# Splitting each expert weight load in two and refilling its up part before its down part

## The chip, the cores and the metric

The kernel runs on one core of a Trainium2 chip. The metric is the device time of one execution in microseconds (us), the median over several executions. In what follows a kilobyte (KB) is 1024 bytes, as in the profile's list of transfers; MB and GB/s are decimal, as in its rates.

## The reference

The program is a chain of two transformer blocks on 256 tokens of width 1024, all in 32-bit floats. The first block has two layers: attention mixers, then a dense feed-forward network in layer 0 and a mixture of experts in layer 1. The second block has two more layers, each with two feed-forward networks and a mixer. Only the mixture of experts is touched here:

```python
def _swiglu(x, w1, w3, w2):
    return (jax.nn.silu(x @ w1) * (x @ w3)) @ w2
...
    logits = (xt @ w_router).astype(jnp.float32)
    top_v, top_e = lax.top_k(logits, TOP_K)
    gates = jax.nn.softmax(top_v, axis=-1)
...
    def run(args):
        xb, e = args
        return _swiglu(xb, w1[e], w3[e], w2[e])
```

There are 8 experts with a hidden width of 3584, and every token goes to 2 of them. Each expert has three matrices: `w1` and `w3` (1024 x 3584, the up products) and `w2` (3584 x 1024, the down product).

## The kernel before

**The pieces.** The host lays the experts' weights out in pieces of 128 hidden columns, 28 pieces to an expert and 224 in all. A piece has one row of 12 KB for each of the 128 partitions: the first 8 KB of a row hold the piece's share of `w1` and `w3` (the up part, `EXPERT_UP` words), the last 4 KB that of `w2` (the down part). The pieces stream through a buffer in on-chip memory with seven places (`expert_unit(q)`, line 426; `ROUND` is 7), so an expert is four rounds of seven.

**The loads.** SyncE issues all of them (lines 512 to 526). The first seven pieces have static addresses and wait for the buffers of the stage before (line 513, `unit_used`). The other 217 go through `load_round` (line 516): for each place q it waits until TensorE has finished the down products of the piece that lay there before (line 518, semaphore `expert_used`, one increment for each finished piece), then issues one transfer of 1536 KB (line 519). A finished transfer adds 16 to the place's own semaphore `expert_loaded[q]`. After the last one SyncE waits for all 224 pieces to be used (line 526) and goes on to the weights of the next network. SyncE has nothing else in its queue during this stage.

**The products.** TensorE runs `expert_rounds` (line 806). It works one piece ahead: the up products of piece q come first, then the down products of piece q-1, so that ScalarE (line 1427, silu) and VectorE (line 1848, the gate product) have time between them. Before the up products it waits for the piece (line 812); after them it increments `moe["hidden"]` (line 815); before the down products it waits for the gate product (line 819), and after them it increments `expert_used` (line 820). In the form that runs here the tokens of an expert are gathered into 80 slots first (line 803), the up products are line 828 and the down products line 838, and at the end of an expert the result is turned and scattered back (lines 845, 850 and 858).

```python
up(q).then_inc(moe["hidden"].sem, 1)
...
pe.wait_ge(*moe["gated"].by(e, ROUND * g + q))
down(q - 1).then_inc(expert_used, 1)
```

The order on TensorE is therefore up 0, up 1, down 0, up 2, down 1, and so on to up 6, down 5, down 6 in each round.

Of the kernel before, what the change touches and what calls it, by code (L numbers as in the profile page):

```python
# [15 lines left out]
P = 128  # L16
# [44 lines left out]
EXPERT_UNIT = 3 * KT * P  # L61
EXPERT_UP = 2 * KT * P
ROUND = 7
EXPERT_UNITS = EXPERT_FF // P
ROUNDS = EXPERT_UNITS // ROUND
# [147 lines left out]
def build(nc, a, out):  # L213

    with ExitStack() as ctx:
# [17 lines left out]
        def view(kb, words, pattern=None, **sizes):  # L233
            v = arena[:, int(kb * 256):int(kb * 256) + words]
            return v.rearrange(pattern, **sizes) if pattern else v
# [16 lines left out]
        hidden = view(64, 2 * FFN_STEPS * SEQ, "p (n t) -> p n t", n=2 * FFN_STEPS)  # L252
# [103 lines left out]
        def new(name):  # L356
            return ctx.enter_context(nc.semaphore(name))
# [26 lines left out]
        moe = Signals(new, "expert_", hidden=EXPERT_UNITS, silu=EXPERT_UNITS, gated=EXPERT_UNITS, taken=4)  # L384
        expert_loaded = [new(f"expert_unit{q}_loaded") for q in range(ROUND)]
# [40 lines left out]
        def expert_unit(q):  # L426

            at = (2 * (MOE_START % SLOTS) + q) % (2 * SLOTS) * EXPERT_UNIT
            return ring[:, at:at + EXPERT_UNIT]
# [39 lines left out]
        @block.sync  # L469
        def _(sp):  # L470
            def load(c, turns, source, words=GEMM):

                if not (isinstance(turns, int) and c + SLOTS * turns < SLOTS):
                    sp.wait_ge(unit_used, c - SLOTS + 1 + SLOTS * turns)
                base = (c % SLOTS) * UNIT
                sp.dma_start(ring[:, base:base + words], source).then_inc(loaded[c % SLOTS], 16)

            def load_ffn(name, n, c0, turns):

                for u in range(FFN_STEPS):  # L480
                    load(c0 + u, turns, a[name + "_up"][(n * FFN_STEPS + u) * P:(n * FFN_STEPS + u + 1) * P, :])
                for d in range(DOWN_UNITS):
                    words = 2 * D * min(2, FFN_STEPS - 2 * d)
                    load(c0 + FFN_STEPS + d, turns, a[name + "_down"][(n * DOWN_UNITS + d) * P:(n * DOWN_UNITS + d + 1) * P, 0:words], words)

            for i in range(KT // 2):
                for place, name, words in ((arena, "xT", 2 * SEQ), (ring, "first_wide", 2 * 512)):
                    last = i == KT // 2 - 1 and name == "first_wide"
                    sp.dma_start(place[:, i * words:(i + 1) * words], a[name][0:P, i * words:(i + 1) * words]).then_inc(loaded[0] if last else x_loaded[i], 16)
            narrow = {1: ("latent1", KT * (LATENT - 512)), 8: ("w_uq", 3 * 768), 9: ("w_ukv", 2 * D), MIX1: ("ple_proj", 2 * D)}  # L490
            c = 0
            for l in range(LAYERS):
                wide = 0
                for u in range(MIX1 + PLE):
                    if c == 0:
                        wide += 1
                    elif u in narrow:
                        name, words = narrow[u]
                        load(c, 0, a[name][l * P:(l + 1) * P, :], words)
                    else:  # L500
                        load(c, 0, a["first_wide"][(l * 18 + wide) * P:(l * 18 + wide + 1) * P, :])
                        wide += 1
                    c += 1
                    if c == 2:

                        sp.wait_ge(start_loaded, 16 * START_LOADS)
                    if c == SLOTS:
                        sp.dma_start(x_rows[:], a["x_rows"][:, :]).then_inc(start_loaded, 16)
                if l == 0:
                    load_ffn("dense", 0, c, 0)  # L510
                    c += FFN_UNITS
            for q in range(ROUND):
                sp.wait_ge(unit_used, MOE_START - SLOTS + 1 + q // 2)
                sp.dma_start(expert_unit(q), a["experts"][q * P:(q + 1) * P, :]).then_inc(expert_loaded[q], 16)
            def load_round(e, g):

                for q in range(ROUND):
                    sp.wait_ge(expert_used, ROUND * (ROUNDS * e + g) + q - ROUND + 1)
                    sp.dma_start(expert_unit(q), a["experts"][bass.ds((e * EXPERT_UNITS + ROUND * g + q) * P, P), :]).then_inc(expert_loaded[q], 16)

            with sp.Fori(1, ROUNDS) as g:
                load_round(0, g)
            with sp.Fori(1, EXPERTS) as e:
                with sp.Fori(0, ROUNDS) as g:
                    load_round(e, g)
            sp.wait_ge(expert_used, EXPERTS * EXPERT_UNITS)
            for l in range(LAYERS):
                turns = l * (LAYER2 // SLOTS)
                load_ffn("ffn1", l, BLOCK2, turns)

                for view_, name in ((wsT, "spatial_w"), (bs, "spatial_b")):
                    sp.dma_start(view_, a[name][bass.ds(l * P, P), :].rearrange("p (g t) -> p g t", g=A_GROUPS)).then_inc(s["params"].sem, 16)
                wide = 0
                for u in range(MIX2):
                    c = BLOCK2 + FFN_UNITS + u
                    if u == 3:
                        load(c, turns, a["swa_kv"][bass.ds(l * P, P), :], KT * 256)
                    else:
                        load(c, turns, a["second_wide"][bass.ds((l * (MIX2 - 1) + wide) * P, P), :])
                        wide += 1  # L540
                load_ffn("ffn2", l, FFN2_START, turns)
            sp.wait_ge(*s["mix"].by(LAYERS - 1))
            sp.dma_start(last_row, a["final_norm"][:, :]).then_inc(once["row_loaded"].sem, 16)
            for h in range(HALVES):
                sp.wait_ge(*once["g"].by(0, h + 1))
                sp.dma_start(out[h * P:(h + 1) * P, :], xn[:, h]).then_inc(once["stored"].sem, 16)
            sp.wait_ge(*once["stored"].by(0))
# [73 lines left out]
        def _(pe):  # L621
# [185 lines left out]
            def expert_rounds(e, up, down, ready=None):  # L807

                with pe.Fori(0, ROUNDS) as g:
                    for q in range(ROUND + 1):  # L810
                        if q < ROUND:
                            pe.wait_ge(expert_loaded[q], 16 * (ROUNDS * e + g + 1))
                            if q == 0 and ready is not None:
                                pe.wait_ge(*ready.by(e))
                            up(q).then_inc(moe["hidden"].sem, 1)
                        if q == 1:
                            pe.wait_ge(*route["cleared"].by(e))
                        if q > 0:
                            pe.wait_ge(*moe["gated"].by(e, ROUND * g + q))
                            down(q - 1).then_inc(expert_used, 1)  # L820
# [88 lines left out]
            for l in range(LAYERS):  # L909
# [132 lines left out]
                for i in range(MAPS1 + 3):  # L1042
# [10 lines left out]
                    if i < MAPS1:  # L1053
                        pe.wait_ge(*banks_free(f"scores{i}", l))
                        for m in range(2):
                            if i < PAIRS1:
                                q, k = qT[0:MLA_QK, 2 * i + m, :], kT[0:MLA_QK, 2 * i + m, :]
                            else:
                                q, k = dqT[64 * m:64 * m + 64, i - PAIRS1, :], dkT[64 * m:64 * m + 64, i - PAIRS1, :]
# [106 lines left out]
                if l == 0:  # L1166
                    assert c == DENSE_START
                    pe.wait_ge(*f["ple_sig"].by(l, 1))
                    network(DENSE, c, 0, finish=lambda: turn_end(0))
                    c += FFN_UNITS  # L1170
                else:
                    assert c == MOE_START
                    pe.wait_ge(*once["slotted"].by(0))
                    pe.wait_ge(*f["ple_sig"].by(l))
                    most = pe.value_load(busiest[0:1, 0:1], min_val=0, max_val=SEQ)

                    with pe.If(most <= CAP):
                        with pe.Fori(0, EXPERTS) as e:
                            gather(e)
                            expert_rounds(e, chosen_up, chosen_down, route["columns"])  # L1180
                            expert_result(e)
                    with pe.Else():
                        with pe.Fori(0, EXPERTS) as e:
                            expert_rounds(e, whole_up, whole_down)
# [1482 lines left out]
```

## Time and profile before

| | |
|---|---|
| median of 3 executions | 3140.93 us (3140.9 to 3141.87) |
| the profiled execution, its own time | 3137.98 us |
| its span in the trace | 3136.2 us |
| TensorE (PE) matmul busy | 3082.6 us, 98% of the span |
| VectorE (DVE) busy | 1326.2 us, 42% |
| ScalarE (ACT) busy | 442.7 us, 14% |
| expert weight transfers | 224 of 1536 KB, median 14.3 us from issue to landing |

The span is the time from the first to the last recorded instruction; 1.8 us of the profiled execution lie outside it. An engine's busy time is the sum over its instructions; PEld is TensorE's loading of weights into its array, which overlaps the matmuls. The DMA share of a stretch is the mean busy share of the core's 16 DMA engines; it can come out a little over 1, as neighbouring packets overlap. A packet is one contiguous run moved by one DMA engine. Expert work fills the time from about 859 to about 1677 us of the span.

### The profile page before, as it was taken

To read this page: it belongs to the slowest core of one execution; us is meant where nothing else is said; L and a number is where in the kernel's file an instruction comes from. 1 tells how busy PE (TensorE), PEld (TensorE's weight loads), DVE (VectorE), ACT (ScalarE), POOL (GpSimd) and SP (SyncE) were. 2 spreads that over 40 slices of the span, in tenths; PEclk is the share of its full clock that TensorE was granted. 3 is DMA by queue.
4 is the path that set the end of the run, shared out by engine and by line. 5 is a ranking of instruction groups with operands and counts; after the bars stand their busy time and mean duration, and the time that the engine had idled before them with its cause. 6 is when DMAs were issued, how large, how long until landed. Compare 5 with 4: busy or idle time off the path is not lost.

```text
span 3136.2 us, 79616 instructions
## 1 busy us (share of the span) xinstructions
PE 3082.6 (98%) x36280; PEld 2625.8 (84%) x36280; DVE 1326.2 (42%) x2657; ACT 442.7 (14%) x1076; POOL 53.7 (2%) x86
## 2 busy tenths in 40 slices
PE   9999999999999999999998999999999999999998
PEld 6686894978599999999998967898995976999894
DVE  2252566543201110111013665754566565654465
ACT  1250000042111111111111001111100001111100
POOL 0000000000000000000000000000000000000000
PEclk9999999999999999999999999999999999999999
DMA  7434443532499999999996444333444444434442
GB/s 258 145 113 162 162 161 145 187 131 105 201 398 423 426 426 426 426 426 426 426 426 275 169 174 176 141 145 145 168 180 151 176 165 159 179 135 160 152 172 87
DMA packets 63096, 714.14 MB, mean 228 GB/s; under 512 B 7569, under 2 KB 9233, under 8 KB 11889
## 3 DMA queue, kind: packets, MB, share of 16 engines
q1 hardware_dynamic: 59328, 703.62, 57.0%
q0 software_dynamic: 1008, 5.93, 0.5%
q10 hardware_dynamic: 2624, 2.65, 0.4%
q8 instruction: 102, 1.67, 0.2%
q14 instruction: 34, 0.27, 0.0%
HBM read 709.29 MB, written 1.05 MB: 226 GB/s over the span
## 4 chain that ended last, share of the span: by engine, by line
PE 92%; DMA 4%; DVE 2%; ACT 1%; issue 1%; POOL 0%; SPq 0%; POOLq 0%; DVEq 0%; ACTq 0%
PE psum L637 50%; PE psum L828 13%; PE psum L758 10%; PE psum L838 7%; PE psum L894 5%; DMA weight_ring<-in_experts 4%; PE psum L1235 1%; PE psum L858 1%; PE psum L803 1%; PE psum L675 1%; PE psum L671 1%; PE psum L965 1%; PE psum L670 0%; POOL statistics L559 0%; PE psum L1209 0%
## 5 line engine op out<-in xcount | busy, mean ns | idle before, releaser
L637 PE MATMUL psum<-arena,weight_ring 128*128 128x128 f32 (+1 forms) x6752 | 939.1, 300 | 4.8 <-issue 2.9
L637 PEld LDWEIGHTS psum<-arena,weight_ring 128*128 128x128 f32 x6752 | 882.6, 193 | 48.5 <-issue 10.8
L828 PE MATMUL psum<-arena,weight_ring 128*64 128x80 f32 x14336 | 534.7, 233 | 9.0 <-ACT arena L1437 6.3
L828 PEld LDWEIGHTS psum<-arena,weight_ring 128*64 128x64 f32 x14336 | 513.1, 137 | 13.3 <-ACT arena L1437 7.6
L637 PE MATMUL psum<-weight_ring,arena 128*128 128x128 f32 (+4 forms) x3264 | 494.8, 310 | 2.7 <-DVE arena L2042 2.7
L637 PEld LDWEIGHTS psum<-weight_ring,arena 128*128 128x128 f32 x3264 | 431.9, 192 | 55.0 <-issue 34.2
L1848 DVE TENSOR_TENSOR arena<-arena,psum 128x80 f32<-128x80 f32 x224 | 53.3, 238 | 692.8 <-ACT arena L1427 692.8
L838 PE MATMUL psum<-arena,weight_ring 128*64 128x80 f32 x7168 | 284.8, 233 | 2.8 <-issue 2.8
L838 PEld LDWEIGHTS psum<-arena,weight_ring 128*64 128x64 f32 x7168 | 266.2, 137 | 3.0 <-issue 3.0
L894 PE MATMUL psum<-weight_ring,arena 128*128 128x512 f32 x384 | 167.0, 593 | 0.0
L894 PEld LDWEIGHTS psum<-weight_ring,arena 128*128 128x128 f32 x384 | 72.4, 191 | 86.0 <-issue 85.9
L1427 ACT ACTIVATE arena<-psum 128x80 f32<-128x80 f32 x224 | 53.1, 237 | 643.7 <-PE psum L828 643.7
L637 PE MATMUL psum<-arena 128*128 128x128 f32 (+3 forms) x1072 | 135.8, 279 | 0.0
L758 PE MATMUL psum<-weight_ring,arena 128*128 128x512 f32 x270 | 135.5, 593 | 0.0
L1737 DVE TENSOR_TENSOR weight_ring<-weight_ring,psum 128x256 f32<-128x256 f32 x50 | 21.1, 421 | 259.6 <-ACT weight_ring L1414 259.6
L637 PEld LDWEIGHTS psum<-arena 128*128 128x128 f32 (+1 forms) x1072 | 126.4, 186 | 2.1 <-issue 1.0
L758 PE MATMUL psum<-weight_ring 128*128 128x512 f32 x260 | 125.5, 593 | 0.0
L758 PEld LDWEIGHTS psum<-weight_ring 128*128 128x128 f32 x260 | 49.6, 191 | 62.0 <-issue 62.0
L758 PEld LDWEIGHTS psum<-weight_ring,arena 128*128 128x128 f32 x270 | 50.8, 191 | 60.1 <-issue 60.1
L637 PE MATMUL psum<-weight_ring 128*128 128x128 f32 x800 | 97.5, 276 | 0.0
L637 PEld LDWEIGHTS psum<-weight_ring 128*128 128x128 f32 x800 | 93.4, 192 | 0.0
L758 PE MATMUL psum<-arena,weight_ring 128*128 128x512 f32 x180 | 86.3, 593 | 0.0
(279 smaller groups left out, 2324.9 us busy)
## 6 DMA issues: line engine op xcount, KB each, us to landing
weight_ring<-in_experts SPq DMA_DIRECT2D x224, 1536.0 KB, 14.3
weight_ring<-in_ffn_up SPq DMA_DIRECT2D x44, 2048.0 KB, 7.7
weight_ring<-in_second_wide SPq DMA_DIRECT2D x42, 2048.0 KB, 7.8
weight_ring<-in_first_wide SPq DMA_DIRECT2D x35, 2048.0 KB, 8.7
weight_ring<-in_ffn_down SPq DMA_DIRECT2D x20, 2048.0 KB, 7.7
weight_ring<-in_dense_up SPq DMA_DIRECT2D x11, 2048.0 KB, 8.0
weight_ring<-in_dense_down SPq DMA_DIRECT2D x5, 2048.0 KB, 7.9
weight_ring<-in_ffn_down SPq DMA_DIRECT2D x4, 1024.0 KB, 5.3
```

What stands on the lines that cost most here:

```text
L637: m = pe.matmul(o, lhs, rhs, start=i == 0, stop=i == len(terms) - 1)
L671: return pe.matmul(o[:, P:MAP], q[:, P:SEQ], k, start=True, stop=True)
L675: m = pe.transpose(o[:, n * P:(n + 1) * P], weights[:, n * P:(n + 1) * P], ident[:])
L758: return pe.matmul(psum[:, bank], lhs, rhs, start=p == 0, stop=p == FFN_STEPS - 1, skip_group_check=True)
L803: mm = pe.matmul(psum[g * STRIP:(g + 1) * STRIP, 6 + k // 4, k % 4 * CAP:(k % 4 + 1) * CAP], X[:, h, at:at + STRIP], slots_hot[:, h, :], s ...
L828: mm = pe.matmul(psum[g * STRIP:(g + 1) * STRIP, q % 4, m * CAP:(m + 1) * CAP], w[:, m, k, g * STRIP:(g + 1) * STRIP], chosen[:, k, :], st ...
L838: mm = pe.matmul(psum[g * STRIP:(g + 1) * STRIP, 4 + k // 4, k % 4 * CAP:(k % 4 + 1) * CAP], w[:, at:at + STRIP], hT[:, q % 4, 0:CAP], sta ...
L858: m = pe.matmul(psum[:, 2 + 2 * h + n], tokens_hot[0:CAP, h, :], expert_rows[0:CAP, n * 512:(n + 1) * 512], start=True, stop=True)
L894: m = pe.matmul(banks(jobs, name)[:, n, :], lhs[:, k, half * P:(half + 1) * P], w[:, k, :], start=k == 0, stop=k == KT - 1, skip_group_che ...
L965: m = pe.matmul(banks(J, "latent0")[:, h, :], xT[:, k, h * P:(h + 1) * P], w[:, k, :], start=k == 0, stop=k == KT - 1, skip_group_check=True)
L1427: nc.scalar.activation(sil[:, q % 2, 0:tokens], psum[:, q % 4, 0:tokens], ACT.Silu).then_inc(moe["silu"].sem, 1)
L1848: v.tensor_tensor(hT[:, q % 4, 0:tokens], sil[:, q % 2, 0:tokens], psum[:, q % 4, apart:apart + tokens], ALU.mult).then_inc(moe["gated"].s ...
```

## The change

Each load of a piece becomes two: `load_part` moves the up part (8 KB of each row) or the down part (4 KB). In `load_round`, the up part waits for `moe["hidden"]`, that is for the up products of the piece that lay there before, and the down part for `expert_used` as the whole piece did. Both parts add 16 to the same semaphore of the place, so TensorE waits for 32 for each piece. The first seven pieces are split as well, under the one wait that they had.

```diff
+            def load_part(q, lo, hi, row):
+
+                sp.dma_start(expert_unit(q)[:, lo:hi], a["experts"][row, lo:hi]).then_inc(expert_loaded[q], 16)
+
             for q in range(ROUND):
                 sp.wait_ge(unit_used, MOE_START - SLOTS + 1 + q // 2)
-                sp.dma_start(expert_unit(q), a["experts"][q * P:(q + 1) * P, :]).then_inc(expert_loaded[q], 16)
+                load_part(q, 0, EXPERT_UP, slice(q * P, (q + 1) * P))
+                load_part(q, EXPERT_UP, EXPERT_UNIT, slice(q * P, (q + 1) * P))
             def load_round(e, g):
 
                 for q in range(ROUND):
+                    row = bass.ds((e * EXPERT_UNITS + ROUND * g + q) * P, P)
+                    sp.wait_ge(moe["hidden"].sem, ROUND * (ROUNDS * e + g) + q - ROUND + 1)
+                    load_part(q, 0, EXPERT_UP, row)
                     sp.wait_ge(expert_used, ROUND * (ROUNDS * e + g) + q - ROUND + 1)
-                    sp.dma_start(expert_unit(q), a["experts"][bass.ds((e * EXPERT_UNITS + ROUND * g + q) * P, P), :]).then_inc(expert_loaded[q], 16)
+                    load_part(q, EXPERT_UP, EXPERT_UNIT, row)
...
-                            pe.wait_ge(expert_loaded[q], 16 * (ROUNDS * e + g + 1))
+                            pe.wait_ge(expert_loaded[q], 32 * (ROUNDS * e + g + 1))
```

## Rows read from the trace of the kernel before

**Rows 1.** The page: DMA busy share in tenths and rate, 40 equal slices.

```profile
DMA  7434443532499999999996444333444444434442
GB/s 258 145 113 162 162 161 145 187 131 105 201 398 423 426 426 426 426 426 426 426 426 275 169 174 176 141 145 145 168 180 151 176 165 159 179 135 160 152 172 87
```

**Rows 2.** Chain that ended last, 855 to 1690 us: start, length, what ran.

```profile
859.07 4.65 PE psum L828 x128
...
964.89 4.65 PE psum L828 x128
...
1066.94 4.65 PE psum L828 x128
...
1169.45 4.65 PE psum L828 x128
...
1272.75 4.65 PE psum L828 x128
...
1582.66 4.65 PE psum L828 x128
...
1652.89 19.59 DMA weight_ring<-in_experts
...
1674.96 2.24 PE psum L838 x64
```

**Rows 3.** Instructions of line 828 (up products): idle before them until, us, times.

```profile
  DMA weight_ring<-in_experts: 5.2, 18
```

**Rows 4.** Windows, 860 to 890 us: lengths, engines, clock, DMA share, GB/s.

```profile
860.00:865.00 5.00, 5.00 (x151) 5.00 (x148) 0.47 (x2) 0.79 (x3) 0.00 (x0) 1.00 0.78 324
865.00:870.00 5.00, 5.00 (x152) 5.00 (x149) 0.24 (x1) 0.24 (x1) 0.00 (x0) 1.00 0.77 292
870.00:875.00 5.00, 4.63 (x135) 4.53 (x131) 0.48 (x2) 0.47 (x2) 0.00 (x0) 1.00 0.95 389
875.00:880.00 5.00, 3.06 (x89) 2.96 (x87) 0.24 (x1) 0.24 (x1) 0.00 (x0) 1.00 0.98 362
880.00:885.00 5.00, 4.25 (x122) 4.08 (x119) 0.24 (x1) 1.52 (x2) 0.00 (x0) 1.00 0.93 355
885.00:890.00 5.00, 4.91 (x142) 4.91 (x143) 0.24 (x1) 0.24 (x1) 0.00 (x0) 1.00 0.99 391
```

**Rows 5.** Windows, the last expert load: same columns as rows 4.

```profile
1670.00:1672.00 2.00, 2.00 (x64) 2.00 (x62) 0.24 (x1) 0.24 (x1) 0.00 (x0) 1.00 0.29 123
```

**Rows 6.** Timeline, 845 to 905 us: start, length, engine, line, operation, count.

```profile
850.89 2.90 SPq L514 DMA_DIRECT2D weight_ring<-in_experts  x3
...
859.07 4.65 PE L828 MATMUL psum<-arena,weight_ring 128*64 128x80 f32 x128 [0.79 <-ACT arena L1437]
...
865.02 37.34 SPq L519 DMA_DIRECT2D weight_ring<-in_experts  x11
```

**Rows 7.** Issues from the experts' weights: durations min/median/max in ns; landing times.

```profile
L519 SPq MOVE weight_ring<-in_experts x217: 29/29/29, 865.0 to 1652.8; - x109
L519 SPq DMA_DIRECT2D weight_ring<-in_experts x217: 332/333/347, 865.0 to 1652.9; - x109
...
DMA to landing us min/median/max: 6.3/14.3/20.9
```

**Rows 8.** DMA, 1000 to 1600 us: all packets, then the issues.

```profile
DMA packets 23413, 255.80 MB, mean 426 GB/s; under 512 B 2597, under 2 KB 2597, under 8 KB 2597
...
weight_ring<-in_experts SPq DMA_DIRECT2D x163, 1536.0 KB, 15.0
```

**Rows 9.** DMA, 6 to 14 us: all packets, then two of the queues.

```profile
DMA packets 1618, 3.12 MB, mean 390 GB/s; under 512 B 520, under 2 KB 776, under 8 KB 1618
...
q1 hardware_dynamic: 808, 2.42, 77.7%
q10 hardware_dynamic: 810, 0.70, 26.9%
```

**Rows 10.** DMA, 1684 to 1698 us, where 2048 KB transfers queue up.

```profile
DMA packets 413, 6.00 MB, mean 428 GB/s; under 512 B 47, under 2 KB 47, under 8 KB 47
```

## The prediction

> **What bounds the kernel now.** I read first the page's slices, to see which stretch lives on what. The DMA engines are full (9 tenths) from the 13th slice to the 21st and at 426 GB/s for eight of them; elsewhere the rate is mostly under 200 GB/s [rows 1]. The full stretch is the expert stage, the only one that the change touches. Next the chain of waits of that stage: the entries of two up products in one go mark the start of an expert. Experts 0 and 1 take 964.89 - 859.07 = 105.8 and 102.05 us, expert 2 takes 102.5, expert 3 takes 103.3, and from 1272.75 to 1582.66 three more take 309.9, again 103.3 each [rows 2]. So there are two limits close to each other. TensorE alone needs about 102.05 us for an expert once it has begun; the transfers need 28 pieces of 1.573 MB at 426 GB/s, 3.69 us each, 103.4 us. From about expert 2 on the transfers are the longer, and the last pieces arrive just in time: the stage ends with a wait of 19.59 us on one transfer, then up and down products [rows 2]. TensorE's plain idling for weights looks like nothing, 5.2 us in 18 waits [rows 3]; it is all the room there is between the two limits, and the chain shows which of them sets the end.
>
> From those I take two prices. **One:** how much the stage could gain if weights always were there: 0.45 us in expert 2, 1.25 in each of experts 3 to 6, about as much in expert 7, in all 6.7 us. **Two:** the end of the stage is the end of the transfers plus a fixed tail. The last bytes move until 1670.0 + 2 x 123/426 = 1670.6 us [rows 5], the last down products end at 1677.2 [rows 2]: a tail of 6.6 us, which the change leaves as it is. After it the next network's loads and products follow, each moved by what the stage is moved by.
>
> **The change, part by part.**
>
> *The earlier up part.* After the first up products at about 861.4 us (half of the 4.65 us that start at 859.07) an up part could be issued; now the first whole piece is issued at 865.02 [rows 6]. Later up parts go out together with the down part of the piece before: SyncE stands at that piece's `expert_used` when `hidden` of the next is already counted, as TensorE does up q+1 ahead of down q. So at every moment one up part more has been asked for, 1.049 MB, never more. That is worth time only where the queue was short of requests: at 426 GB/s the queue lacks (102+134) GB/s x 5 us = 1.18 MB between 860 and 870 us, and (37+64+71+35) x 5 us = 1.04 MB from 870 to 890 [rows 4], 2.2 MB in all. One up part of it can be made up: 1.049 MB / 426 GB/s = **2.46 us** earlier end of the transfers. Later the rate is full and there is nothing to win by asking earlier.
>
> *SyncE's queue.* The wait on `hidden` is new. Behind it stand the down part of the same place, which waits for something later anyway, and the next pieces; nothing else is in that queue until the next network's loads, behind the wait for all 224 pieces. No other queue (POOL, ACT) is passed. An issue takes 333 ns and its address move 29 ns [rows 7]; two of each per piece make some 0.7 us of the 3.69, at a time when transfers wait 14.3 us to land. Cost nothing; without that cover the down part would go out some 0.36 us late.
>
> *TensorE's wait* is the same instruction with 32 for 16; a piece is ready when its down part is, which is second in the queue, as its last bytes are now. Cost nothing. The 7 first pieces are split too, and lie in a stretch with idle DMA behind them [rows 4]: their extra cost is in front of the shortage and is taken up by it.
>
> *The doubled transfers.* The bytes stay, the packets don't. In 600 us of the full stretch 163 issues go with 23413 packets, 2597 of them under 512 B [rows 8]. The 2597 are close to 16 for each transfer: one small packet per DMA engine, by its size the count on the semaphore; the rest is 8 data packets of 12 KB per engine. A split piece has 8 of 8 KB, 8 of 4 KB and 2 small ones: 9 packets more per engine and piece. What does a packet cost beside its bytes? No row has this split, so I solve it from two stretches in which the engines are full. With b for a byte and p for a packet in one engine: 16 x 600 us = 255.80 MB x b + 23413 p [rows 8], and 16 x 8 us = 3.12 MB x b + 1618 p [rows 9], a stretch of small rows at 390 GB/s. The result is b = 36.8 ns per 1000 bytes (27.2 GB/s per engine) and p = **8.2 ns**. As a check, 16 KB rows should then run at about 428 GB/s (eight packets of 611 ns and one small one), and they do [rows 10]. If the cost belonged to the transfer and not to the packet, a transfer of today would hold 9 x 8.2 = 74 ns of it, and a second one would bring the same 74 ns: the estimate doesn't hang on that. So a piece goes from 3.69 to **3.76 us** of transfer.
>
> The Trainium skill, "DMA: Bandwidth & Descriptors", section "Why small descriptors are slow (HBM only)", gives about 3 cycles of the engine's bus for each packet and 32 bytes of descriptor traffic, which at the 850 MHz and 32 B per cycle of the same page I estimate at 4.7 ns. By that the extra would be 42 ns a piece and the sum below +6.4 us, where the rows' 8.2 ns give twice as much; no row shows the bus itself.
>
> *The sum.* Of 217 pieces 7 are issued between 865 and 890 us, while the queue is short and extra time is hidden; 210 remain, each on the path once the transfers run without a gap. 210 x 0.074 = +15.5 us, less 2.46 = **+13.0 us**. The transfers then become the bound from about expert 1 on, with experts of 28 x 3.76 = 105.4 us. The profiled execution goes from 3137.98 to about 3151.0; the median shown is 2.95 us above that execution, so I forecast 3140.93 + 13.0 = **3153.9 us**.
>
> *Bounds.* Below: the split costs nothing, p = 0, and the head start stays: -2.5 us. Above: in rows 9 the 810 packets of the other queue cost nothing and the 808 of SyncE's queue carry it all; the same two equations then give p = 20.9 ns, 188 ns a piece, +37 us. I take 8.2 ns, as it alone also fits 16 KB rows and counts every packet alike.
>
> **The rivals.**
>
> *The split is free* (chance 0.16): neighbouring transfers overlap in the engines so fully that the small packets hide behind data; the share of 1.01 at full rate speaks for some overlap, the two-stretch fit against it. Then only the head start is left: 3140.93 - 2.5 = 3138.4, no change that can be measured, and not slower. It decides where the extra is under 2.46/210 = 12 ns a piece. The further end is TensorE's own limit, -6.7 us (3134.2), which would need pieces that move faster in two than in one; no row shows such a thing, and this is nearly all of my chance for faster.
>
> *Shorter rows also draw less from memory, or boundaries between transfers leave gaps* (chance 0.12): in the short stretch from 870 to 890 us the rate is 355 to 391 GB/s at shares of 0.93 to 0.99 [rows 4], so engines count as busy and move less when few transfers are queued. A further 50 to 110 ns a piece gives +24 to +36 us, 3165 to 3177. Against it: the queue is deep in the stage, 14.3 us to landing.
>
> *Each transfer pays its fixed time in the stream* (chance 0.01): a piece alone lands in 6.3 us [rows 7] for 3.69 us of bytes, 2.6 us beside them; 210 x 2.6 us would be +546 us, 3687. The rows refute it: 163 pieces in 600 us are one each 3.68 us [rows 8], so that time is already spent beside other transfers. The Trainium skill, "SBUF — State Buffer", section "The DMA setup-cost knee (why “@ 1 MiB” ≠ asymptote)", states such a roughly fixed 2 us for every transfer and asks for the largest single transfer; the trace agrees with the size for a lone piece, not for a queue of them.
>
> *The up part isn't asked for earlier* (0.03): if SyncE were late at the wait, the head start falls away and +15.5 us remain, 3156.4.
>
> **How the numbers follow.** The forecast's case has 0.68; its own range, for 35 to 110 ns a piece, is +5 to +21 us, 3146 to 3162. The range adds the nearer parts of the first and third rival: 3142 to 3165. What a measurement can tell from no change is 0.2%, 6.3 us. Slower by more needs over 42 ns a piece: most of the forecast's case and the rivals above it, 0.76. Within: the free split and the low end of the forecast, 0.22. Faster by more would need all of TensorE's slack of 6.7 us: 0.02.
>
> **What the profile after would show.** Right: 448 issues of 1024 and 512 KB; a first up part at about 861.4 us; no hole in the DMA rate from 864 to 868 us; under-512-B packets twice as many per piece; 417 to 419 GB/s in the full stretch; experts of about 105.4 us from the second or third on, and TensorE waiting some 20 us in all for weights; the tail of 6.6 us and every later stage as long as before. Wrong: a rate still at 426 (the split is free), under 410 (dearer), or a TensorE clock granted at less than 1.00 within the stage.

## The result, and the profile after

The changed kernel takes 3152.28 us, the median of 7 executions (3151.53 to 3153.51); the kernel before, measured beside it, 3140.91 us, also of 7. The ratio is 1.0041 with an interval of 1.0031 to 1.0050: 11.4 us slower, where 13.0 was forecast and 0.2%, 6.3 us, is what can be told from no change. One execution of a variant below, the one with both parts late, took 6082.93 us at a granted clock of 0.85; it is left out of that variant's figures.

The page of the changed kernel, its slices and its list of transfers, against [rows 1]:

```profile
DMA  7434443432599999999997444434444444534442
GB/s 259 142 114 160 161 164 151 176 134 103 209 402 417 418 418 418 418 418 418 418 418 310 164 157 175 158 134 161 161 166 167 164 177 150 186 127 161 154 174 87
...
weight_ring<-in_experts SPq DMA_DIRECT2D x224, 1024.0 KB, 15.6
weight_ring<-in_experts SPq DMA_DIRECT2D x224, 512.0 KB, 14.9
```

The engines are as full as before in the expert stage, but at 418 GB/s in place of 426; the slice in which the stage ends goes from 275 to 310 GB/s, as the transfers go on for longer. The chain of waits of the changed kernel, 850 to 1700 us, against [rows 2] (up products are line 836 now):

```profile
860.67 4.65 PE psum L836 x128
...
967.62 4.65 PE psum L836 x128
...
1069.68 4.65 PE psum L836 x128
...
1173.73 4.65 PE psum L836 x128
...
1279.11 4.65 PE psum L836 x128
...
1666.55 20.52 DMA weight_ring<-in_experts
...
1689.55 2.24 PE psum L846 x64
```

Expert 0 takes 106.95 us, expert 1 102.06 (TensorE's own pace, as before), expert 2 104.05 and expert 3 105.38: the transfers' pace is reached within expert 2, and it is 28 pieces of 3.76 us. From the first up products to the landing of the last piece it is 1666.55 + 20.52 - 860.67 = 826.4 us; before, 1652.89 + 19.59 - 859.07 = 813.4. The difference is 13.0 us. The last down products end 4.7 us after the last piece has landed (1689.55 + 2.24 - 1687.07), as they did before (1677.20 - 1672.48).

The two profiled spans differ by 13.6 us. Of the other 0.6 us, 1.6 come before the stage, which starts later by that much, and 1.0 is won back after it. The 1.6 us is no work of the change. These are the row products ahead of the stage, in the timelines of the kernel before and of the changed kernel:

```profile
838.34 7.11 PE L894 MATMUL psum<-weight_ring,arena 128*128 128x512 f32 x16
```

```profile
838.24 8.81 PE L902 MATMUL psum<-weight_ring,arena 128*128 128x512 f32 x16
```

The same 16 products take 1.7 us more, and the granted clock from 840 to 844 us is 0.65 on average where it was 1.00. A fall of this kind between 838 and 846 us is in ten of the fourteen profiles of this document.

Where the queue was short, windows that begin with the first up products, with the same columns as [rows 4]: the kernel before, then the changed kernel.

```profile
859.07:864.07 5.00, 5.00 (x144) 5.00 (x146) 0.27 (x2) 1.72 (x3) 0.00 (x0) 1.00 0.94 394
864.07:869.07 5.00, 5.00 (x150) 5.00 (x148) 0.44 (x2) 0.24 (x1) 0.00 (x0) 1.00 0.62 222
```

```profile
860.67:865.67 5.00, 4.85 (x133) 4.76 (x134) 0.27 (x2) 1.73 (x3) 0.00 (x0) 1.00 1.03 425
865.67:870.67 5.00, 4.62 (x133) 4.61 (x134) 0.44 (x2) 0.24 (x1) 0.00 (x0) 1.00 0.87 326
```

The gap between the first pieces and the refills is smaller: the first up part goes out 2.6 us after the first up products begin, where the first refill had gone out 6.0 us after them. And the full stretch of the changed kernel, all packets and issues from 1000 to 1600 us, against [rows 8]:

```profile
DMA packets 45900, 250.67 MB, mean 418 GB/s; under 512 B 5102, under 2 KB 5102, under 8 KB 25505
...
weight_ring<-in_experts SPq DMA_DIRECT2D x160, 1024.0 KB, 17.1
weight_ring<-in_experts SPq DMA_DIRECT2D x160, 512.0 KB, 16.0
```

In the same 600 us the engines move 5.13 MB less and 22487 packets more. At 36.8 ns per 1000 bytes that is 189 engine-us for 22487 packets, **8.4 ns a packet** if all packets are counted alike; the prediction took 8.2 from a stretch of quite different transfers.

### The profile page after: what moved, and what is told of

It reads as the page before. It is cut to its first block, busy times and chain, and to the rows that moved or that the text cites. A ratio compares the mean times of both kernels' runs of the same rounds, so it can differ in the third digit from the quotient of the medians.

```text
span 3149.8 us, 80274 instructions
## 1 busy us (share of the span) xinstructions
PE 3087.8 (98%) x36280; PEld 2624.4 (83%) x36280; DVE 1326.1 (42%) x2657; ACT 443.1 (14%) x1076; POOL 53.7 (2%) x86
## 3 DMA queue, kind: packets, MB, share of 16 engines
HBM read 709.29 MB, written 1.05 MB: 226 GB/s over the span
## 4 chain that ended last, share of the span: by engine, by line
PE 91%; DMA 5%; DVE 2%; ACT 1%; issue 1%; POOL 0%; SPq 0%; POOLq 0%; DVEq 0%; ACTq 0%
PE psum L645 50%; PE psum L836 13%; PE psum L766 10%; PE psum L846 6%; PE psum L902 5%; DMA weight_ring<-in_experts 5%; PE psum L1243 1%; PE psum L866 1%; PE psum L811 1%; PE psum L683 1%; PE psum L679 1%; PE psum L973 0%; PE psum L678 0%; PE psum L1217 0%; POOL statistics L567 0%
## 5 line engine op out<-in xcount | busy, mean ns | idle before, releaser
L836 PEld LDWEIGHTS psum<-arena,weight_ring 128*64 128x64 f32 x14336 | 513.5, 137 | 23.8 <-DMA weight_ring<-in_experts 15.6
L1745 DVE TENSOR_TENSOR weight_ring<-weight_ring,psum 128x256 f32<-128x256 f32 x50 | 21.1, 421 | 259.6 <-ACT weight_ring L1422 259.6
## 6 DMA issues: line engine op xcount, KB each, us to landing
weight_ring<-in_experts SPq DMA_DIRECT2D x224, 1024.0 KB, 15.6
weight_ring<-in_experts SPq DMA_DIRECT2D x224, 512.0 KB, 14.9
```

Of the source, the lines that this page charges most:

```text
L836: mm = pe.matmul(psum[g * STRIP:(g + 1) * STRIP, q % 4, m * CAP:(m + 1) * CAP], w[:, m, k, g * STRIP:(g + 1) * STRIP], chosen[:, k, :], st ...
```

## The experiments

Times are medians, differences are to the kernel before on the same chip in the same session, and ratios carry their intervals. Where a session says "the kernel before" its median was 3138.6 to 3139.2 us.

**Is it the transfers or the order?** Both parts late, as the whole piece was:

```diff
-                    sp.wait_ge(moe["hidden"].sem, ROUND * (ROUNDS * e + g) + q - ROUND + 1)
-                    load_part(q, 0, EXPERT_UP, row)
                     sp.wait_ge(expert_used, ROUND * (ROUNDS * e + g) + q - ROUND + 1)
+                    load_part(q, 0, EXPERT_UP, row)
                     load_part(q, EXPERT_UP, EXPERT_UNIT, row)
```

> Every piece still moves in two transfers, but both wait until the old piece's down products are done, as the whole piece did before the change. If the price lies in the doubled packets or transfers (74 ns a piece, 210 pieces) and the head start is real, the full price shows without the rebate: +15.5 us against the kernel before, 2.5 us more than the changed kernel, 418 GB/s in the full stretch, and a hole in the DMA rate before the first refill as in the kernel before. If the price came from the new wait and the order of SyncE's queue, the time is that of the kernel before, within 3 us.

It took 3155.40 us, +16.7, ratio 1.0050 (1.0037 to 1.0063), at 418 GB/s from 1000 to 1600 us:

```profile
DMA packets 45901, 250.62 MB, mean 418 GB/s; under 512 B 5100, under 2 KB 5100, under 8 KB 25520
```

The price is there without the new wait, so it belongs to the doubled transfers.

**Packet or transfer?** One transfer for each piece, its row in two runs:

```diff
-                    sp.dma_start(expert_unit(q), a["experts"][...]).then_inc(expert_loaded[q], 16)
+                    sp.dma_start(halves(expert_unit(q)), halves(a["experts"][row, :])[:, :, 0:EXPERT_UNIT // 2]).then_inc(expert_loaded[q], 16)
```

> One transfer for each piece, asked for as before the change, but each 12 KB row lies in memory as two runs of 6 KB with a gap of 256 bytes between them, so it must move as two packets: 8 data packets more per engine and piece, no semaphore packet and no transfer more. If the price belongs to the packet (8.2 ns): 8 x 8.2 = 66 ns a piece, 419 GB/s, +13.8 us against the kernel before. If it belongs to the transfer: 426 GB/s and within 2 us of the kernel before.

3154.64 us, +16.0, ratio 1.0051 (1.0038 to 1.0064). Its packets from 1000 to 1600 us:

```profile
DMA packets 43338, 250.62 MB, mean 418 GB/s; under 512 B 2548, under 2 KB 2548, under 8 KB 43338
```

The small packets are about as many as before (2548 to 2597), so the transfers are not doubled; the data packets are, and the rate falls all the same. The price belongs to the packet and not to the transfer.

Which packets? Counted over all of them this kernel gives (255.80 - 250.62) MB x 36.8 ns = 191 engine-us over 19925 packets, 9.6 ns each, more than the 8.4 above. But beside the kernel with both parts late it moves the same 250.62 MB with nearly the same number of data packets (40790 and 40801) and half the small ones (2548 and 5100). So the small packet of a transfer costs nothing that shows here, unless the gaps between the runs cost as much as it saves; but pieces whose rows lie 12 KB apart (the last kernel below) move 22.18 MB from 1018 to 1070 us, where the kernel before moves 22.17. The price then lies on the data packets: 9.5 ns each in this kernel, and 189 engine-us over 19982 more data packets, 9.4 ns, in the changed kernel.

**Is it in proportion?** Three parts of 512 KB:

```diff
-                    load_part(q, 0, EXPERT_UP, row)
+                    load_part(q, 0, EXPERT_UP // 2, row)
+                    load_part(q, EXPERT_UP // 2, EXPERT_UP, row)
...
-                            pe.wait_ge(expert_loaded[q], 32 * (ROUNDS * e + g + 1))
+                            pe.wait_ge(expert_loaded[q], 48 * (ROUNDS * e + g + 1))
```

> The changed kernel with its up part cut once more: three transfers of 512 KB for each piece, 18 packets and 2 transfers more than before. With 8.2 ns for a packet (or 74 ns for a transfer): 148 ns a piece, 410 GB/s, 210 x 0.148 = 31.1 us less the head start of 2.5 us, +28.6 us against the kernel before. If shorter rows lose more than in proportion (memory, gaps between transfers), it is well over +35 us.

3168.40 us, +29.7, ratio 1.0093 (1.0078 to 1.0107); its packets in the same stretch:

```profile
DMA packets 67500, 245.79 MB, mean 410 GB/s; under 512 B 7500, under 2 KB 7500, under 8 KB 67500
```

Again (255.80 - 245.79) MB x 36.8 ns / (67500 - 23413) = 8.4 ns over all packets, and 9.4 ns over the 39184 more data packets. A row of 4 KB costs the same beside its bytes as one of 8 KB; there is no further loss.

**The head start.** Once more the changed kernel and the variant with both parts late, on one chip, then the early up part in expert 0 alone and in all experts but 0:

> The changed kernel once more, beside its variant without the early up part on the same chip: +13.0 us against the kernel before, and 2.5 us less than that variant if the head start is worth what the prediction gave it; the same as that variant if not.

> Both parts wait for the down products, on the same chip as the changed kernel: +15.5 us against the kernel before, 2.5 us more than the changed kernel; the first time it was +17, so up to 4 us more than the changed kernel would also fit a head start that also covers TensorE's early pauses.

```diff
             with sp.Fori(1, ROUNDS) as g:
-                load_round(0, g)
+                load_round(0, g, expert_used)
...
-                    load_round(e, g)
+                    load_round(e, g, moe["hidden"].sem)
```

> The changed kernel, but in expert 0 both parts wait for the down products; from expert 1 on the up part is early. If the head start pays only where the queue is short, in expert 0: no rebate, +15.5 to +17.5 us against the kernel before, as the variant with both parts late throughout. If early up parts are worth something along the way: clearly less than that, toward +13.

> The complement: the up part is early only in the refills of expert 0, late from expert 1 on. If the whole head start is won there: +13 us, as the changed kernel, 2.5 us less than with both parts late. If it is won elsewhere or not at all: +15.5 to +17.5.

| up part early | over the kernel before, us | ratio (interval) |
|---|---|---|
| everywhere (first measurement) | +11.4 | 1.0041 (1.0031 to 1.0050) |
| everywhere (again) | +14.9 | 1.0044 (1.0030 to 1.0058) |
| in expert 0 alone | +13.3 | 1.0042 (1.0028 to 1.0056) |
| nowhere | +16.7 | 1.0050 (1.0037 to 1.0063) |
| nowhere (again) | +17.6 | 1.0052 (1.0038 to 1.0066) |
| in all but expert 0 | +16.7 | 1.0056 (1.0042 to 1.0070) |

The intervals overlap, so no single pair proves it; but the three measurements with an early up part in expert 0 lie at +11.4 to +14.9 us and the three without at +16.7 to +17.6, and what happens after expert 0 makes no difference that shows. On one chip the changed kernel was 2.6 us ahead of the variant with both parts late. Windows from the first up products on show the place: first the kernel with early parts in expert 0 alone, then the one with early parts in all others.

```profile
862.94:867.94 5.00, 5.00 (x140) 4.98 (x142) 0.27 (x2) 1.73 (x3) 0.00 (x0) 1.00 1.04 428
867.94:872.94 5.00, 4.48 (x130) 4.32 (x126) 0.45 (x2) 0.24 (x1) 0.00 (x0) 1.00 0.93 365
```

```profile
859.65:864.65 5.00, 5.00 (x138) 4.92 (x140) 0.27 (x2) 1.72 (x3) 0.00 (x0) 1.00 0.97 397
864.65:869.65 5.00, 5.00 (x149) 5.00 (x148) 0.44 (x2) 0.24 (x1) 0.00 (x0) 1.00 0.60 201
```

That is 1.0 MB ahead in the first ten us, one up part. The traces do not all keep it. In the first 50 us of the stage the changed kernel's first profile moved 19.7 MB, against 18.5 to 18.7 in the three profiles without early parts in expert 0. Its second profile and that of early parts in expert 0 alone moved only 18.8 and 18.9 MB. These two are the slowest of five executions each, with TensorE at a lower clock in expert 0 (the last section), and from the first up products to the landing of the last piece they took 828.5 and 829.8 us, where the three profiles without the head start took 829.4 to 830.7. So the head start rests on the medians and on one trace.

**Head start without the price?** Split only the first refill, everything else whole (a whole piece adds 32 to its semaphore):

```diff
+            for q in range(ROUND):
+                row = slice((ROUND + q) * P, (ROUND + q + 1) * P)
+                sp.wait_ge(moe["hidden"].sem, q + 1)
+                load_part(q, 0, EXPERT_UP, row)
+                sp.wait_ge(expert_used, q + 1)
+                load_part(q, EXPERT_UP, EXPERT_UNIT, row)
-            with sp.Fori(1, ROUNDS) as g:
+            with sp.Fori(2, ROUNDS) as g:
```

> Only the first refill of each of the seven places is split, with its up part early; all other pieces move whole, so the packet price falls away where the queue is full. If the head start is worth what the prediction gave it: 2.5 us less than the kernel before (a ratio of 0.9992), 426 GB/s in the full stretch and no hole in the DMA rate before the first refill. If the head start is not real, the time of the kernel before.

> Whole pieces but for the first refill of each place. 2.5 us less than the kernel before if the head start survives; the first time it was 1.0 us more, with an expert 0 of 108.1 us in place of 105.8, as TensorE paused longer in its first rounds. If those pauses eat the head start whenever the queue is fuller there, expert 0 is again over 107 us and the time within 1 us of the kernel before.

3139.70 us, +1.0, and 3140.25 us, +1.1, both with a ratio of 1.0003 (0.9994 to 1.0012). The 2.5 us did not come; the intervals end at -1.9 us, short of it. The expectation of the second run fell as well: in its profile expert 0 took 106.1 us, not over 107, and still nothing was gained. The second run's windows show what the first refill's advance is followed by; under them the same stretch of the kernel before, whose 337 is 391 [rows 4]:

```profile
885.00:890.00 5.00, 4.16 (x119) 4.00 (x116) 0.00 (x0) 1.17 (x2) 0.00 (x0) 1.00 0.96 337
890.00:895.00 5.00, 5.00 (x151) 5.00 (x148) 0.48 (x2) 0.31 (x2) 0.00 (x0) 1.00 0.93 353
895.00:900.00 5.00, 5.00 (x151) 5.00 (x149) 0.47 (x2) 0.48 (x2) 0.00 (x0) 1.00 0.94 378
```

```profile
890.00:895.00 5.00, 5.00 (x152) 5.00 (x148) 0.48 (x2) 0.47 (x2) 0.00 (x0) 1.00 1.02 425
895.00:900.00 5.00, 5.00 (x150) 5.00 (x148) 0.24 (x1) 0.24 (x1) 0.00 (x0) 1.00 0.99 408
```

The second refill is asked for whole and late again, while the queue is still short, and the advance is given back there: (391 + 425 + 408 - 337 - 353 - 378) GB/s x 5 us = 0.8 MB of the 1.05. Counted from the first up products of each, this kernel is 1.0 MB ahead of the kernel before after 25 us and 0.05 MB ahead after 50. That is a reading of one profile beside another; the medians of the table, where early parts through all of expert 0 go with a gain, fit it but do not prove it.

**The other way round: fewer packets.** Pairs of pieces in rows of 24 KB from expert 1 on, then the same pairs in rows of 12 KB:

```diff
+                for q in range(0, ROUND, 2):
+                    pieces = min(2, ROUND - q)
+                    sp.wait_ge(expert_used, ROUND * (ROUNDS * e + g) + q + pieces - 1 - ROUND + 1)
...
+                        sp.dma_start(ring[:, at:at + 2 * EXPERT_UNIT], rows.rearrange("(p s) w -> p (s w)", s=2)).then_inc(expert_loaded[q], 32)
...
+                            if q % 2 == 0:
+                                pe.wait_ge(expert_loaded[q], 16 * min(2, ROUND - q) * (ROUNDS * e + g + 1))
```

> The change the other way round: from expert 1 on the pieces 0 and 1, 2 and 3, 4 and 5 of a round lie side by side in memory and move in one transfer of 3072 KB with rows of 24 KB, asked for when the second of them is used up; piece 6 and all of expert 0 move singly as before. A round then has 36 packets per engine in place of 63. At 8.2 ns for a packet that saves 27 x 8.2 / 7 = 31.6 ns a piece: 430 GB/s from expert 1 on, 196 pieces x 31.6 ns = 6.2 us less than the kernel before (a ratio of 0.998), which is about TensorE's own limit. If the price is neither a packet's nor a transfer's, nothing is gained, and the later request may cost up to 3 us.

> As the kernel with pairs, but memory lies as before, so a pair's transfer moves two rows of 12 KB for each partition: the data packets are those of the kernel before, only 3 semaphore packets and 3 transfers in 7 pieces fall away. If the price belongs to the packet: 3 x 8.2 / 7 = 3.5 ns a piece, 426 to 427 GB/s, within 1 us of the kernel before. If it belongs to the transfer (74 ns each): 31.7 ns a piece, 430 GB/s, 6.2 us less.

3161.62 us, +23.0, ratio 1.0074 (1.0060 to 1.0087), and 3167.87 us, +29.3, ratio 1.0090 (1.0076 to 1.0104). Both expectations of the time fell. The price per packet did not: late in expert 1, from 1018 to 1070 us, the kernel with 24 KB rows moves

```profile
DMA packets 1169, 22.36 MB, mean 430 GB/s; under 512 B 131, under 2 KB 131, under 8 KB 131
```

430 GB/s as expected, and the one with 12 KB rows 427 in the same stretch, and they lie 6.2 us apart, the 196 x 31.6 ns that the packets were expected to save. What was lost lies elsewhere. The rate of the kernel with 24 KB rows from 960 to 1680 us, in slices of 18 us, and windows of it at the start of expert 2:

```profile
GB/s 335 415 436 423 434 433 337 421 429 430 427 436 350 421 445 419 429 440 333 423 436 427 434 431 335 422 433 431 433 427 330 425 437 426 426 434 334 436 437 427
...
1078.00:1080.00 2.00, 2.00 (x64) 2.00 (x62) 0.00 (x0) 0.00 (x0) 0.00 (x0) 1.00 0.79 332
1080.00:1082.00 2.00, 2.00 (x65) 2.00 (x62) 0.24 (x1) 0.24 (x1) 0.00 (x0) 1.00 0.10 43
1082.00:1084.00 2.00, 2.00 (x66) 2.00 (x62) 0.08 (x1) 0.24 (x1) 0.00 (x0) 1.00 0.81 197
```

The queue runs dry a few us after each of the seven experts from 1 to 7 begins; in the three windows it lacks (98 + 387 + 233) GB/s x 2 us = 1.4 MB. The seven poor slices (330 to 350 GB/s) together lack 656 GB/s x 18 us = 11.8 MB of what 430 GB/s would move, 27.5 us of transfers; less the 6.2 us saved on packets that leaves 21.3. The end of the stage adds to it: a window of its last transfer, and the last down products.

```profile
1692.00:1694.00 2.00, 2.00 (x64) 2.00 (x62) 0.24 (x1) 0.24 (x1) 0.00 (x0) 1.00 0.13 55
```

```profile
1698.97 2.24 PE psum L864 x64
```

The last bytes move until 1692.0 + 2 x 55/430 = 1692.3 us, 832.6 us after the first up products (at 859.67), where it was 811.5: 21.1 us more. The last down products follow 8.9 us after them, where it was 6.6: with pairs, TensorE begins on the last pair only when both its pieces are there. Together that is 23.4 us. To see whether the late request or TensorE's wait for two pieces makes them, all pieces were asked for singly again and only that wait was kept:

```diff
-                    load_pairs(e, g)
+                    for q in range(ROUND):
+                        sp.wait_ge(expert_used, ROUND * (ROUNDS * e + g) + q - ROUND + 1)
+                        load_piece(q, e * EXPERT_UNITS, g)
```

> The kernel with pairs, but every piece moves and is asked for singly; only TensorE still waits for both pieces of a pair at once. If the pairs lost their time because they are asked for late and the queue runs dry after each expert: no dry spells, 426 GB/s, and only the end comes later, by about one piece, 3 to 4 us. If they lost it because TensorE has to wait for two pieces to land: about +20 us again.

3144.66 us, +5.5, ratio 1.0017 (1.0008 to 1.0026), at 425 GB/s from 1000 to 1600 us with nothing like those spells: its poorest slice of 15 us is at 401 GB/s, that of the kernel with pairs at 321. Its last down products too come late after the last bytes, 8.8 us. TensorE's wait is the smaller part; the rest goes with asking for two pieces at once. No kernel tried was faster than the kernel before.

## Why the prediction was right

**The bound.** The end of the stage is the end of the transfers, and what is added to a piece is added 210 times. It holds: experts of 105.38 us where 105.4 was said, and TensorE's waits for weights go from 5.2 to 24.9 us where some 20 were said (15.6 of them stand before weight loads, 9.2 before matmuls):

```profile
  DMA weight_ring<-in_experts: 24.9, 71
```

That the stage of the first profile is longer by just the 13.0 us of the forecast is luck to a us or two: in the changed kernel's second profile it is 15.1 us. Three readings were a little off. The slices at 9 tenths begin with the 12th, not the 13th. The transfers become the bound in expert 2 and not in expert 1, which still takes 102.06 us. And the tail, reckoned as there from the last bytes (at 1686.0 + 2 x 23/418 = 1686.1 us), is 5.7 us in place of 6.6; from the landing of the last piece it is 4.7 us both times.

```profile
1686.00:1688.00 2.00, 1.85 (x53) 1.69 (x51) 0.24 (x1) 0.14 (x1) 0.00 (x0) 1.00 0.06 23
```

**The doubled transfers.** The term was 74 ns a piece, +15.5 us, from 8.2 ns for each of 9 packets. The three measurements without the head start gave +16.7 to +17.6 us; the stretch gives 8.4 ns, so 210 x 9 x 8.4 ns = 15.9 us. The term came out 1 to 2 us low at most. The prediction left open whether the packet or the transfer pays and said that the sum does not hang on it; the row cut in two without a second transfer settles it for the packet. It counted every packet alike, though, and the price lies on the 8 data packets, 9.4 to 9.5 ns each. That 8.2 came so near is in part luck: in [rows 9] 520 of the 1618 packets are small, and without the small ones the same two equations give 12.9 ns, 103 ns a piece and +19.2 us for the sum. The estimate by the Trainium skill, "DMA: Bandwidth & Descriptors", section "Why small descriptors are slow (HBM only)", 4.7 ns, lies below every one of the stretches here (8.2 to 9.6 ns, however the packets are counted).

**The head start.** The term was -2.46 us. The same-chip difference is 2.6 us, and by the medians it arises in expert 0 as said. A difference of this size is within the intervals, so the term is borne out and not proven. The step "later the rate is full and there is nothing to win by asking earlier" fits the kernel with early parts in all experts but 0. One statement was too simple, by the reading of the profiles: an advance of one up part is only kept while the requests that follow are early too, as long as the queue is short. Splitting the first refill alone was expected to win 2.5 us by that simpler view and won nothing.

**The signs that failed.** "No hole in the DMA rate from 864 to 868 us" was right to 868 and wrong just after: the down part of the first refill waits for TensorE's first down products, which a pause of 0.53 us made late, and from 868 to 869 us the rate is 70 GB/s.

```profile
868.00:869.00 1.00, 1.00 (x36) 1.00 (x32) 0.00 (x0) 0.00 (x0) 0.00 (x0) 1.00 0.50 70
```

A granted clock under 1.00 within the stage was named as a sign of being wrong. The first profile does not have it, the second does, and its stage is 2.1 us longer than the first's. That is small beside the packets' price, and the full stretch of the second profile moves 418 GB/s all the same.

**What was costed at nothing.** SyncE's doubled issues, its new wait and TensorE's count of 32 show no time of their own. Both parts late, with the old order of waits, is not faster but slower; and the kernel with rows cut in two, with one issue for each piece and the old count of 16, takes 3154.64 us beside 3155.40.

**The rivals.** The free split, fixed time in the stream and gaps between transfers are excluded by the rates of 418 and 410 GB/s; shorter rows lose in proportion to their data packets. Were the up part not asked for earlier, all rows of the table would be alike.

## What to carry to other kernels

Where a stage lives on full DMA engines, count packets as well as bytes: here each contiguous run costs about 9.5 ns on its engine beside 36.8 ns per 1000 bytes, while the small packet that a second transfer adds costs nothing that shows. Splitting a load so that part of it can be asked for earlier paid here only where the queue was short, 2.5 us at most, and, so far as the profiles can be read, only if the requests that follow were early as well. Larger transfers save packets but free and fill the buffer in larger steps, which can dry the queue and lengthen the tail for more than the packets save.

## What was not expected of the hardware

**The granted clock falls where TensorE looks busy.** Ahead of the stage, after 32 products of 8 columns, the changed kernel's second profile shows

```profile
840.00:844.00 4.00, 4.00 (x6) 1.72 (x6) 3.24 (x22) 1.49 (x2) 0.00 (x0) 0.50 0.00 0
885.00:890.00 5.00, 4.80 (x91) 4.80 (x92) 0.00 (x0) 0.00 (x0) 0.00 (x0) 0.66 0.75 289
```

half clock (1.2 GHz) from 840 to 844 us, and 16 row products take 9.59 us there for 7.11 at full clock. It is in some profiles and not in others, of whole and of split kernels: the stage starts at 859.1 to 859.7 us in the four without it and at up to 863.2 in the ten with it. The executions of each kernel scatter by a few us, and this can be one source of it. The second row is in expert 0, after pauses of 0.54, 0.75 and 2.21 us that end in "issue". Such a fall within expert 0 was seen in three of the six profiles of kernels whose first refill is early (expert 0 then took 108 us) and in none of the eight others. Whether the fuller queue brings it about is open.

**Instruction loads travel on the same engines.** From 860 to 895 us, in TensorE's first passes through its loop, the DMA queue for instructions moves five to six packets of 16 KB, in the kernel before

```profile
q8 instruction: 5, 0.08, 0.9%
```

and TensorE makes pauses there that end in "issue": 3.2 us in all in the kernel before, 3.9 in the changed kernel and 4.6 with three parts. That a fuller queue makes them longer would fit these three but not the others: they are 2.1 to 3.7 us in the kernels with whole pieces or pairs, whose first refills go out as in the kernel before, and 4.1 in one profile with both parts late. What sets them is open.
